# Residual of the first three tiles by accumulating DMAs, pooling in pairs, and a new order in the second tile of a hybrid decoder layer

### What does this kernel compute?

```python
def _layer(x, c, conv_buf, h0, pool_buf, ffn_buf, pos0, ...):
    mod = silu(c) @ w_ada + b_ada
    sh1, sc1, ga1, sh2, sc2, ga2 = split(mod)             # six parts of 1024
    h = _rms(x, g_pre1) * (1 + sc1) + sh1
    u = h @ w_in                                          # 1024 -> 1536
    xb, gb, pb = u[..., :512], u[..., 512:1024], u[..., 1024:]
    xc, new_conv = _causal_dwconv(xb, conv_buf, w_conv, b_conv)
    hr, h_last = _rglru(xc, h0, w_a, b_a, w_i, b_i, lam)  # h_t = a_t h_(t-1) + b_t
    lru_out = hr * gelu(gb)
    pz, new_pool = _multiscale_pool(pb, pool_buf, pos0)   # mean over the window, minus u
    pz = einsum('btgi,gij->btgj', pz, w_pool) * pool_scale
    m = concat([lru_out, pz]) @ w_out
    x = x + ga1 * _rms(m, g_post1)                        # the residual that the change moves
    h2 = _rms(x, g_pre2) * (1 + sc2) + sh2
    up = h2 @ w_up                                        # 1024 -> 2 * 2816
    upc, new_ffn = _causal_dwconv(up, ffn_buf, w_fconv, b_fconv)
    f = (gelu(upc[..., :2816]) * upc[..., 2816:]) @ w_down
    x = x + ga2 * _rms(f, g_post2)
```

### What does the change do?

1. For tiles 0 to 2, VectorE only scales W into one of two buffers (`rt` and `rtb`, by the parity of the sub-tile). GpSimd then issues a DMA with `accum_op=ADD` that adds the buffer onto the rows of x. The second norm, its squares and the spill wait for that DMA. Tiles 3 and 4 keep the add on VectorE.
2. The fourth pooling group gets a bf16 buffer like the others. GpSimd makes one sum of neighbours (`pairs`), and TensorE takes eight matmuls over every second tap of it, and one for the subtracted u. `pool_adds` (four adds, a scaling, a subtraction, and for the first tile the ramp) and `tail_p` are gone.
3. In the second tile, and around it, `ada(3)` and `ada(4)`, the broadcasts, some squares and first norms stand elsewhere in the order of TensorE, ScalarE and VectorE. The second squares of the tile before come later on ScalarE in each tile. The load of w_out is issued later on GpSimd.

```diff
@@ -143,12 +143,11 @@
         G1 = at("G1", 95808, [128, 1024])
         hb = at("hb", 99904, [128, 4, 1024], BF16)
         mixT = at("mixT", 108096, [128, 8, TM], BF16)
-        pzin = at("pzin", 116288, [128, TM], BF16)
-        ub = [at("ub0", 117312, [128, 1 + TM + 7], BF16), at("ub1", 118368, [128, 3 + TM + 5], BF16), at("ub2", 181920, [128, 7 + TM + 1], BF16)]
-        wps = at("wps", 119424, [128, 3, 128], BF16)
-        wpn = at("wpn", 139648, [128, 3, 128], BF16)
-        ramp = at("ramp", 182976, [128, 2, 8])
-        lead = at("lead", 183040, [128, 3, 8], BF16)
+        ub = [at("ub0", 117312, [128, 1 + TM + 7], BF16), at("ub1", 118368, [128, 3 + TM + 5], BF16), at("ub2", 181920, [128, 7 + TM + 1], BF16), at("ub3", 179808, [128, 15 + TM + 1], BF16)]
+        wps = at("wps", 116288, [128, 4, 128], BF16)
+        wpn = at("wpn", 139648, [128, 4, 128], BF16)
+        ramp = at("ramp", 182976, [128, 2, 16])
+        lead = at("lead", 183104, [128, 4, 16], BF16)
         gg = at("gg", 120384, [128, 4, TM])
         xc = at("xc", 128576, [128, 4, TM])
...
         xn = at("xn", 196448, [128, 2, 1024])
         rt = at("rt", 204640, [128, 1024])
+        rtb = at("rtb", 184128, [128, 1024])
         hb2 = at("hb2", 208736, [128, 2, 1024], BF16)
 
...
-        def tails(k, c):
-
-            return NPT + c + 1 if k == NPT else k + 1
+        def up3(k):
+
+            N, Sq, TS = seqs(k)
+            return v3(up[:, 0:Sq * (15 + TS)], k)
+
+        def by_dma(k):
+
+            return k < NPT - 1
+
+        def rows_done(k, i):
+
+            return (d_ac[i], 16 * (k + 1)) if by_dma(k) else (v_x1, sub(k, i) - sub(NPT - 1, 0) + 1)
+
+        def rts(k, i):
+
+            return (rt, rtb)[i % 2]
 
         def c4(ap2d):
...
@@ -515,29 +524,27 @@
                 N = seqs(k)[0]
                 need(d_wpool, 16)
                 need(v_wp, 1)
-                if g == 3:
-                    pe.wait_ge(g_pz, k + 1)
-                else:
-                    need(g_hp, 4 * k + g + 1)
-                    need(a_P, 4 * k + g + 1)
+                need(g_hp, 4 * k + g + 1)
+                need(a_P, 4 * k + g + 1)
                 if k == 0:
                     need(a_bc, 2)
-                    need(v_pz, min(g, 2) + 1)
+                    need(v_pz, g + 1)
                 if k < NPT:
                     need(v_rw, sub(k - 1, 3) + 1)
                     need(a_Z, 4 * k + g - 1)
                 else:
                     need(a_P, 4 * NT)
-                if g == 3:
-                    pe.matmul(ps[:, z_bank(k, g), 0:N], lhsT=wpool_sb[:, g, :], rhs=pzin[:, 0:N], start=True, stop=True).then_inc(p_Z, 1)
-                    return
                 TS = seqs(k)[2]
                 w = 2 ** (g + 1)
                 u3 = ub3(k, g)
+                if g == 3:
+                    need(g_pz, k + 1)
                 z3 = v3(ps[:, z_bank(k, g), 0:N], k)
                 pe.matmul(z3, lhsT=wpn[:, g, :], rhs=u3[:, :, w - 1:w - 1 + TS], start=True, stop=False)
-                for t in range(w if g else 1):
-                    ins = pe.matmul(z3, lhsT=wps[:, g, :], rhs=u3[:, :, t:t + TS], start=False, stop=(k > 0 and t == (w if g else 1) - 1))
+                taps = (0,) if g == 0 else range(0, 15, 2) if g == 3 else range(w)
+                src = up3(k) if g == 3 else u3
+                for t in taps:
+                    ins = pe.matmul(z3, lhsT=wps[:, g, :], rhs=src[:, :, t:t + TS], start=False, stop=(k > 0 and t == taps[-1]))
                 if k == 0:
                     ins = pe.matmul(ps[:, z_bank(k, g), 0:w - 1], lhsT=wpool_sb[:, g, :], rhs=lead[:, g, 0:w - 1], start=False, stop=True)
                 ins.then_inc(p_Z, 1)
...
@@ -635,13 +642,13 @@
                 gates(k, 0)
                 if k == 0:
                     shift_in(1)
-                if k == 1:
-                    ada(4)
                 Q(k, 2)
                 if k == 1:
-                    bcast(2)
+                    ada(3)
                 gates(k, 1)
                 Q(k, 3)
+                if k == 1:
+                    bcast(2)
                 if k >= 1:
                     Z(k - 1, 0)
                     Z(k - 1, 1)
@@ -663,9 +670,9 @@
                     Q(1, 0)
                     ada(2)
                     Q(1, 1)
-                    ada(3)
                     continue
                 if k == 1:
+                    ada(4)
                     bcast(3)
                 W(k - 1, 0)
                 W(k - 1, 1)
...
@@ -725,7 +732,7 @@
 
             def sq2(k, i):
                 s = sub(k, i)
-                act.wait_ge(v_x1, s + 1)
+                act.wait_ge(*rows_done(k, i))
                 need(a_ch, ch.n)
                 ch.inc(act.activation(out=c4(junk[:]), in_=x1_rows(k, i), func=AF.Square, accum_out=stat(S_N2, s)))
...
@@ -943,14 +940,13 @@
                 tanh(k, 0)
                 evX(k, 2)
                 evG(k, 2)
-                if k == 1:
-                    spread(2, G1)
                 tanh(k, 1)
                 if k >= 2:
                     sq2(k - 2, 2)
-                    sq2(k - 2, 3)
                 evX(k, 3)
                 evG(k, 3)
+                if k == 1:
+                    spread(2, G1)
                 if k >= 1:
                     evZ(k - 1, 0)
                     evZ(k - 1, 1)
@@ -959,9 +955,11 @@
                     sq1(1, 0)
                 if k >= 1:
                     evZ(k - 1, 2)
+                if k >= 2:
                     sq1(k + 1, 2)
+                    sq2(k - 2, 3)
                 evP(k, 0)
-                if k >= 1:
+                if k >= 2:
                     sq1(k + 1, 3)
                 if k == 0:
                     sq1(1, 1)
@@ -986,13 +984,17 @@
                     evG(1, 0)
                     continue
                 evZ(k - 1, 3)
-                rstd1(k + 1, 2, 2)
                 if k >= 2:
+                    rstd1(k + 1, 2, 2)
                     rstd2(k - 2, 2)
                 decay(k, 0)
                 decay(k, 1)
                 evP(k, 2)
                 evP(k, 3)
+                if k == 1:
+                    sq1(2, 2)
+                    sq1(2, 3)
+                    rstd1(2, 2, 2)
                 if k == 1:
                     spread(3, SC2)
                 sqW(k - 1, 0)
@@ -1003,17 +1005,17 @@
                 sqW(k - 1, 1)
                 rstdW(k - 1, 1, 1)
                 mult(k, 1)
-                sq2(k - 1, 0)
                 sqW(k - 1, 2)
                 rstdW(k - 1, 2, 1)
                 evX(k + 1, 0)
-                sq2(k - 1, 1)
-                rstd2(k - 1, 0)
                 sq1(k + 2, 0)
                 sq1(k + 2, 1)
                 rstd1(k + 2, 0, 2)
+                sq2(k - 1, 0)
                 sqW(k - 1, 3)
                 rstdW(k - 1, 3, 1)
+                sq2(k - 1, 1)
+                rstd2(k - 1, 0)
                 evG(k + 1, 0)
             sq2(NPT - 1, 2)
...
@@ -1210,23 +1212,28 @@
                 s = sub(k, i)
                 v.wait_ge(a_rW, scaled(k, i))
                 need(*((d_mG, 16) if k == NPT else (a_bc, 2)))
-                need(v_x1, s)
+                if i >= 2:
+                    need(*rows_done(k, i - 2))
+                elif k:
+                    need(*rows_done(k - 1, i + 2))
                 if s == 0:
                     need(d_ms[0], 16)
                     need(p_bc, 1)
                 gate = G1s if k == NPT else G1[:]
-                v.scalar_tensor_tensor(out=rt[:], in0=bank2(w_bank(k, i)), scalar=stat(S_W, s), in1=gate, op0=ALU.mult, op1=ALU.mult).then_inc(v_rw, 1)
+                v.scalar_tensor_tensor(out=rts(k, i)[:], in0=bank2(w_bank(k, i)), scalar=stat(S_W, s), in1=gate, op0=ALU.mult, op1=ALU.mult).then_inc(v_rw, 1)
+                if by_dma(k):
+                    return
                 v.wait_ge(v_rw, s + 1)
                 if k < NPT:
                     v.wait_ge(d_xr[i], 16 * (k + 1))
-                v.tensor_tensor(out=x1_rows(k, i), in0=c4(rt[:]), in1=x1_rows(k, i), op=ALU.add).then_inc(v_x1, 1)
+                v.tensor_tensor(out=x1_rows(k, i), in0=c4(rts(k, i)[:]), in1=x1_rows(k, i), op=ALU.add).then_inc(v_x1, 1)
 
             def n2(k, i):
                 if not has(k, i):
                     return
                 s = sub(k, i)
                 v.wait_ge(a_r2, 2 * k + i // 2 + 1)
...
@@ -1305,14 +1312,18 @@
             conv_of(0, 0)
             ev_bin(1)
             for k in range(NT):
+                if k == 1:
+                    n1(2, 0)
                 conv_of(k, 1)
+                resid(k - 2, 3)
+                if k >= 2:
+                    n1(k + 1, 0)
                 if k == 1:
-                    ev_ada(4)
-                resid(k - 2, 3)
-                if k >= 1:
-                    n1(k + 1, 0)
+                    n1(2, 1)
                 conv_of(k, 2)
-                if k >= 1:
+                if k == 1:
+                    ev_ada(3)
+                if k >= 2:
```

(138 more changed lines are left out.)

37 lines of the change are left out of this document (removed).

### What does the profiler show before the change?

The page is one execution under the profiler, slowest core; times in us unless marked ns, Lnnn a source line. Parts: engine busy times, 40 slices in busy tenths (PEclk is TensorE's granted clock), DMA queues, the critical chain, the costliest instruction groups (busy, mean ns, idle before and its releaser), DMA issues.

```text
span 851.7 us, 12973 instructions; the slowest of 8 cores (842.1 to 851.7 us)
## 1 busy us (share of the span) xinstructions
PE 736.0 (86%) x3800; PEld 345.5 (41%) x3800; DVE 531.4 (62%) x809; ACT 450.5 (53%) x860; POOL 257.4 (30%) x315
## 2 busy tenths in 40 slices
PE   0169689898969373999999999999999999999996
PEld 0034324233424231454454545445454444444442
DVE  0024594398896858398888888888888832322232
ACT  3025944778888374377666666665666621111211
POOL 2001262254836432044434434434434310000000
PEclk9978799899989698899999999999999999999999
DMA  9999959454928147733436422121210262233221
GB/s 195 172 168 210 211 108 175 54 177 107 264 104 199 61 118 183 146 81 52 79 70 125 91 44 40 25 51 25 42 35 2 50 210 99 100 130 117 99 99 74
DMA packets 58533, 93.52 MB, mean 110 GB/s; under 512 B 29632, under 2 KB 38220, under 8 KB 57440
## 3 DMA queue, kind: packets, MB, share of 16 engines
q0 software_dynamic: 10848, 35.52, 24.9%
q1 hardware_dynamic: 47064, 55.56, 22.1%
q10 hardware_dynamic: 552, 1.62, 0.6%
HBM read 101.87 MB, written 19.53 MB: 143 GB/s over the span
## 4 chain that ended last, share of the span: by engine, by line
PE 72%; DMA 7%; issue 6%; DVE 6%; ACT 6%; POOL 1%; another core or an unknown queue 1%; DVEq 0%; ACTq 0%; POOLq 0%; SPq 0%
PE ps L599 37%; PE ps L622 18%; DMA sb_stage<-w_ada 4%; PE ps L497 4%; PE ps L560 4%; PE ps L434 2%; DMA sb_xn<-xp 2%; PE ps L478 1%; DMA sb_wu<-w_up 1%; PE ps L613 1%; PE ps L432 1%; DVE sb_rt L1218 1%; PE ps L540 1%; DVE sb_mixT L1205 1%
## 5 line engine op out<-in xcount | busy, mean ns | idle before, releaser
L599 PE MATMUL ps<-sb_h2raw,sb_wu 128*128 128x512 bf16 (+1 forms) x1760 | 335.9, 353 | 2.0 <-ACT sb_h2raw L747 1.7
L599 PEld LDWEIGHTS ps<-sb_h2raw,sb_wu 128*128 128x128 bf16 x1760 | 166.2, 97 | 171.2 <-issue 6.0
L1514 POOL TENSOR_TENSOR sb_fT<-sb_acc 128x510 bf16<-128x510 f32 (+1 forms) x110 | 122.4, 1113 | 220.4 <-ACT sb_acc L896 169.8
L1263 DVE SCALAR_TENSOR_TENSOR sb_acc<-ps,sb_vecs,sb_acc 128x510 f32<-128x510 f32 (+1 forms) x220 | 142.6, 667 | 55.0 <-ACT sb_acc L892 55.0
L892 ACT ACTIVATE sb_acc<-ps,sb_beff,sb_vecs 128x510 f32<-128x510 f32 x176 | 133.7, 779 | 72.7 <-PE ps L599 72.2
L1267 DVE SCALAR_TENSOR_TENSOR sb_acc<-ps,sb_vecs,sb_acc 128x510 f32<-128x510 f32 (+1 forms) x220 | 136.4, 661 | 0.1
L622 PE MATMUL ps<-sb_wdA,sb_fT 128*128 128x512 bf16 x576 | 126.9, 379 | 0.0
L1279 DVE SCALAR_TENSOR_TENSOR sb_rt<-ps,sb_stats,sb_G 128x1024 f32<-128x1024 f32 x16 | 20.5, 1283 | 110.6 <-ACT sb_stats L702 110.6
L622 PEld LDWEIGHTS ps<-sb_wdA,sb_fT 128*128 128x128 bf16 x576 | 56.4, 98 | 68.0
L903 ACT ACTIVATE sb_rt<-ps 128x1024 f32<-128x1024 f32 x16 | 16.4, 1024 | 121.9 <-PE ps L622 121.9
L497 PE MATMUL ps<-sb_hT,sb_w_in_sb 128*128 128x512 bf16 (+1 forms) x320 | 72.3, 389 | 4.5 <-ACT sb_gg L813 2.4
(11 more groups left out here) (179 smaller groups left out, 782.2 us busy)
## 6 DMA issues: line engine op xcount, KB each, us to landing
sb_stage<-w_ada POOLq DMA_DIRECT2D x6, 2048.0 KB, 59.2
sb_wu<-w_up POOLq DMA_DIRECT2D x22, 512.0 KB, 5.3
sb_x1l<-x1scr SPq DMA_DIRECT2D x17, 512.0 KB, 4.0
yp<-sb_x1l SPq DMA_DIRECT2D x16, 512.0 KB, 2.9
sb_xn<-xp SPq DMA_DIRECT2D x11, 512.0 KB, 8.9
sb_wdA<-w_down POOLq DMA_DIRECT2D x3, 1536.0 KB, 14.0
sb_xr<-xp SPq DMA_DIRECT2D x8, 512.0 KB, 5.0
x1scr<-sb_xr SPq DMA_DIRECT2D x8, 512.0 KB, 6.9
```

Of the source, the lines that this page charges most:

```text
L599: ins = pe.matmul(ps[:, u_bank(n) + h, 0:N], lhsT=wu[:, j % 4, kk, h, :], rhs=h2T[:, kk, c0:c0 + N], start=(kk == 0), stop=(kk == 7))
L1263: c[h] = ch.inc(v.scalar_tensor_tensor(out=a, in0=u_ps(n, h, 1), scalar=v_ffn(h, j, 1), in1=a, op0=ALU.mult, op1=ALU.add))
L1514: g.tensor_tensor(out=fT[:, j, c0:c0 + N], in0=acc[:, n % 3, 0, 0:N], in1=acc[:, n % 3, 1, 0:N], op=ALU.mult).then_inc(g_f, 1)
```

### How fast was the old version?

| | before |
|---|---|
| time, median of three runs | 853.34 us (851.92 to 853.59) |
| the profiled execution's time | 853.22 us |
| its span, slowest core (all cores) | 851.7 us (842.1 to 851.7) |
| TensorE busy | 736.0 us (86%) |
| TensorE weight loads busy | 345.5 us (41%) |
| VectorE busy | 531.4 us (62%) |
| ScalarE busy | 450.5 us (53%) |
| GpSimd busy | 257.4 us (30%) |
| software DMA queue | 10848 packets, 35.52 MB, 24.9% of 16 engines |
| hardware DMA queue | 47064 packets, 55.56 MB, 22.1% of 16 engines |

### What did the forecast say?

No engine is full; TensorE waits for casts behind VectorE's chain. About 3.3 us per tile over three boundaries (10 us), plus 4 us from the second tile, less 2 us in the sample tile: 12 us, so 841 us, range 832 to 852.

### What happened to the run time?

The edit cost 0.67% of the run time.

The changed kernel takes 858.98 us (median of 20 executions) against 853.54 us for the kernel before (20 executions, timed with it): a ratio of 1.0067, 95% interval 1.0049 to 1.0084. It is slower by 0.67%; the medians differ by 5.4 us.

A forecast was written before the change was run, and what follows sets the result against it.

The forecast's parts named there:

- The added transfers stay hidden.: Accumulating transfers, tiles 0 to 2: about 6.9 us each; third multiply over 10 us after the first, so should stay hidden.
- What leaves VectorE comes off the path.: VectorE's chain between TensorE's waits for casts: work removed there shortens the path until TensorE has no gap, 5.2 us per tile.
- the chain argument: TensorE waits for the next tile's cast behind VectorE's residual, scans, mixing and convolution: 4.96 and 8.25 us in two tiles.
- Eight more matmuls cost 1.9 us a tile and GpSimd's relief gives 2 us back.: Fourth pooling group: eight added matmuls cost TensorE 1.89 us; without GpSimd's adds, scans gain 1.3 us, products 0.7 us.
- The order of the second tile gives 4 us.: Second tile: moving the modulation product that waits 3.34 us for weights, and squares behind the tanh work, gains 4 us.
- The sample tile takes back 2 us.: Sample tile: the longer pooling product, at a lower clock, takes back about 2 us.
- The other side as it was put.: Accumulations take twice as long or hold GpSimd; casts, second squares, third multiply wait 4 to 6 us per tile: 858 us; slower 0.12.

The follow-up runs named there:

- the kernel with the gelu first: The changed kernel with only ScalarE's order differing: fourth output sub-tile's square and next tile's gelu ahead of first squares and second squares; 865.12 us, ratio 1.0115.

### Why was the prediction wrong?

The forecast was 841 us, in a range of 832 to 852; the kernel takes 858.98 us, 0.67% more than the 853.54 us before.

**The main cause.** Twelve accumulating DMAs of 512 KB run in the stretches in which the rows of x for the next tiles are loaded, and they make those loads land late. The load of the sample rows took 9.2 us instead of 7.3, as a mean over the cores (14.2 instead of 7.7 on the slowest), and issues ahead of it on SyncE grew too: it landed 3.9 us later, counted from the same product on TensorE, than in the changed kernel with all adds put back on VectorE. ScalarE takes the squares of those rows in its fixed order, ahead of the next tile's gelu; it waited 13.4 us a core for such loads instead of 3.7, and TensorE waited 16.9 us for the gelu instead of 3.1.

Three runs show the links. With all adds put back on VectorE, and pooling in pairs and the new orders kept, the ratio to before fell from 1.0067 to 1.0021. With the accumulations cut to 64 of 1024 columns, which leaves out most of the residual of tiles 0 to 2 but keeps every issue and semaphore, it fell to 0.9986. With the accumulations whole and ScalarE's squares of the first two sub-tiles of the last two tiles taken of a constant, so that they wait for no load, the kernel took 850.4 us (two executions) instead of 858.98, while the same edit moved the kernel before by 0.7 us only.

Not all of the waiting comes from the accumulations. With all adds on VectorE, ScalarE still waited 7.9 us a core for loads and TensorE 11.0 us for the gelu; with pooling in pairs alone it was 3.6 and 4.6 us. The new orders bring ScalarE to the sample rows 2.9 us earlier, with a load to wait for and the gelu behind it. That part alone did not make the kernel slower than before: its ratio was 1.0021 (0.9994 to 1.0048).

The page "DMA: Bandwidth & Descriptors" of the Trainium skill, section "Queues, rings and completion order", says that each DMA engine serves in turn the queue rows that have work for it, packet by packet. The trace agrees as far as it shows: the loads and the accumulations are on different queues, and the load still took 9.2 us instead of 7.3, as a mean over the cores.

**"The added transfers stay hidden."** This is the step that failed. It took 6.9 us for one of them from a spill of the same size, and asked only whether their own readers would wait. In size it was off: the medians of the four kinds lie between 5.6 and 12.0 us. More so in kind: their own readers hardly waited (the third multiply 2.48 and 1.3 us, on two of eight cores), but others' loads were held up, and ScalarE stood for those. With its squares waiting for no load the kernel took 8.5 us less.

**"What leaves VectorE comes off the path."** Wrong in size. It counted 5.2 us a tile, 3.2 for two adds and 2.0 for faster scans and products. The adds did go and the scans fell from 3.79 to 2.44 us. But the pair of products ahead of them, for which it had counted a gain of 0.7 us, rose from 2.59 to 4.15 us. With all adds on VectorE it fell to 2.15 us. The difference is the accumulation in GpSimd's order: GpSimd waits 4.09 us for VectorE's multiply before it may issue it, and does its own products afterwards, beside VectorE's pair. In three tiles the pair took 3.83, 4.15 and 3.54 us instead of 2.33, 2.59 and 2.34, so this takes back 1.2 to 1.6 us a tile, and with 64 columns the same (4.12 us for the second). With all adds on VectorE, a core's mean span was 847.4 us; with accumulations that carry almost no bytes, 845.7 us. That is 1.8 us for all twelve adds; the medians, 854.14 and 853.66 us, lie closer still. TensorE's wait for the cast fell from 21.2 to 10.9 us a core, as the chain argument said, and came back one step later as a wait for the gelu. ScalarE was next in line: even after the load had come, its squares, roots and a table load took 7.6 us before the gelu (240.08 to 247.70 us on the slowest core). Taking its waits for loads away as well leaves the change only 2.4 us better than the kernel before with the same edit (852.8 and 850.4 us).

**"Eight more matmuls cost 1.9 us a tile and GpSimd's relief gives 2 us back."** The balance holds over the whole kernel: pooling in pairs alone measured a ratio of 1.0002 (0.9987 to 1.0018), with the slow scans at 2.45 us instead of 3.79.

**"The order of the second tile gives 4 us."** The 3.34 us wait for weights did go. The stretch from the first projection of the second tile to the first gate product of the third fell only from 82.0 to 81.2 us, so 0.8 us of the 4 came through, with everything else that changed there. Two new waits of TensorE stand in it, 2.55 us for a cast and 1.41 us for the spread gate row (`sb_G`) on the slowest core. Between the kernel with pooling in pairs alone (83.8 us) and the changed kernel with all adds on VectorE (81.5 us) only the orders differ: there they give 2.3 us, by one profiled execution of each.

**"The sample tile takes back 2 us."** This step was right by itself: from the first gate product of the sample tile to the FFN, pooling in pairs alone needed 54.0 us instead of 52.1. The rest of the change more than gave it back: the changed kernel needed 49.6 us there. No run says which part of it did.

**The other side as it was put.** Its 858 us is what came, for the most part by another way than it named, so the number is in part luck. It had casts, second squares and the third multiply wait 4 to 6 us a tile for slow accumulations or a held GpSimd. Two of these waits did occur, on the two cores that ended last, the slowest among them: GpSimd stood 9.18 and 6.7 us for the rows that the third accumulation adds to, with the cast behind it, and the third multiply waited 2.48 and 1.3 us. In the profiled executions these two cores' spans grew by 10.0 us on average, those of the other six, which have neither wait, by 3.3 us; how much of the 10.0 is this hold and how much the gelu no run parts. That it is not the main cause follows from the run with squares that wait for no load: the same hold stood on three cores there (6.8 to 8.1 us), and the kernel took 850.4 us. No second square waited for an accumulation.

### What carries over to other kernels?

Before work is moved from an engine to a DMA, list the loads that are in flight at that time and who waits for them in order; a transfer that nobody waits for can still delay one that the path needs. Look also at what stands behind its issue: an issue that waits for another engine or for a load holds the issuing engine's own work (here a cast, and products that then ran into VectorE's). A wait of TensorE on one engine is worth no more than the distance to the next one behind it: here 10 us of wait for the cast turned into a wait for the gelu. An engine that works in a fixed order should not wait for a load ahead of work that TensorE needs; but moving one instruction forward there only moves the wait (16.9 us for the gelu became 19.8 us for the casts), while taking the wait itself away gave 8.5 us.

### What did the runs show of the hardware?

- An accumulating DMA of 512 KB from SBUF to SBUF took 5.6 to 12.0 us from issue to landing (medians of four kinds), on a core whose loads of rows of x, of the same size, took 5.1 to 16.5 us (medians too). Cut to 32 KB, it still took 2.8 to 8.1 us.
- SyncE's issue of one 512 KB load grew from 0.55 to 4.07 us on the slowest core when two accumulations were in flight, and from 0.56 to 1.55 us as a mean over the cores; with accumulations of 32 KB, or none, the mean was 0.56 us. The issuer itself was held, and with it every later issue.
- A pair of VectorE products with both operands in SBUF took 1.28 us while GpSimd stood idle and 1.70 us beside a cast of GpSimd. Ahead of the slow scans it took 2.59 us before and 4.15 us in the changed kernel, where GpSimd's own two products (2.32 us) had started 0.3 us earlier and its sum of neighbours followed. One of the two VectorE products took 3.55 us of the 4.15, and GpSimd's three instructions ended 3.0 us after it had started. The pair took 4.12 us with accumulations of 32 KB as well, so it is not their bytes. The page "SBUF — State Buffer" of the Trainium skill, section "Who interferes with whom", says that a VectorE instruction with two inputs in SBUF and a GpSimd instruction that reads SBUF exclude each other, and that the one issued second waits for the whole of the other. The trace agrees. So the relief that shorter work on GpSimd gives to one instruction of VectorE (the scans, 3.79 to 2.45 us) can be lost on another one that GpSimd's work comes to overlap once a wait moves it.
- In some executions two or more cores of the kernel with the gelu first had a mean granted clock near 0.93. In its profiled execution the clock of such a core was low in the late mixer alone, 0.79 between 200 and 400 us, against 0.91 on a core beside it. Stretches of core 3 and core 1 (busy times of TensorE, weight loads, VectorE, ScalarE, GpSimd, then clock, DMA share, GB/s):

```profile
200.00:400.00 200.00, 168.06 (x790) 77.01 (x789) 129.63 (x190) 130.31 (x271) 62.77 (x94) 0.79 0.68 156
400.00:600.00 200.00, 200.00 (x1057) 99.37 (x1056) 172.11 (x308) 130.09 (x241) 83.04 (x84) 1.00 0.36 61
...
200.00:400.00 200.00, 159.13 (x850) 77.00 (x849) 140.54 (x206) 137.40 (x284) 67.34 (x98) 0.91 0.71 158
```

No run tells why.
